# A single token's key and value sums: TensorE products replaced by VectorE folds and a trip through DRAM

**Trace summary.** One profiled execution on the slowest core, in us unless ns is written; L12 is line 12 of the kernel. 1 busy time (PEld: TensorE's weight loads), 2 busy tenths in 40 slices (PEclk: granted clock), 3 DMA queues, 4 the chain that ended last, 5 costly groups with the idle time before them and its releaser, 6 DMA issues.

```text
span 275.5 us, 5424 instructions; the slowest of 8 cores (272.2 to 275.5 us)
## 1 busy us (share of the span) xinstructions
PE 265.3 (96%) x1903; PEld 247.4 (90%) x1903; DVE 144.4 (52%) x266; ACT 89.5 (33%) x174; POOL 36.7 (13%) x38
## 2 busy tenths in 40 slices
PE   7599999999999999999999999999999999999991
PEld 7499999999999879999999999999999999999980
DVE  0256426951404238223672156577677675767575
ACT  2466246330414102000322383422422324242334
POOL 2170332704000006100602300000000000000000
PEclk9779999999999999999999999999999999999997
DMA  6999567500089301999999999999999999999102
GB/s 114 263 299 317 181 195 224 193 4 0 0 228 332 127 2 32 230 347 257 310 308 341 126 103 253 305 333 331 339 329 325 306 316 330 338 332 319 78 2 77
DMA packets 19443, 60.92 MB, mean 221 GB/s; under 512 B 3668, under 2 KB 4184, under 8 KB 19416
## 3 DMA queue, kind: packets, MB, share of 16 engines
q1 hardware_dynamic: 18928, 59.51, 72.5%
q10 hardware_dynamic: 488, 1.06, 2.0%
HBM read 59.44 MB, written 1.12 MB: 220 GB/s over the span
## 4 chain that ended last, share of the span: by engine, by line
PE 94%; DMA 3%; DVE 1%; issue 1%; ACT 1%; ACTq 0%; DVEq 0%
PE ps L1201 37%; PE ps L1282 34%; PE ps L1459 11%; PE ps L1421 5%; DMA ring<-w_kv 3%; PE ps L1352 2%; PE ps L1210 0%; PE ps L1410 0%; PE ps L1379 0%; PE ps L1371 0%; PE ps L1359 0%; PE ps L1370 0%; PE ps L1468 0%; PE ps L1383 0%; PE ps L1393 0%
## 5 line engine op out<-in xcount | busy, mean ns | idle before, releaser
L1282 PE MATMUL ps<-kv_hi,xh_mov 128*128 128x512 f32 x336 | 64.4, 328 | 3.0 <-ACT kv_hi L617 3.0
L1282 PEld LDWEIGHTS ps<-kv_hi,xh_mov 128*128 128x128 f32 x336 | 53.5, 195 | 8.6 <-issue 3.6
L1201 PEld LDWEIGHTS ps<-xn2n,more 128*128 128x128 f32 x368 | 43.0, 191 | 1.0
L1201 PE MATMUL ps<-xn2n,more 128*128 128x129 f32 x368 | 43.1, 274 | 0.0
L1282 PE MATMUL ps<-kv_lo,xh_mov 128*128 128x512 f32 x168 | 36.2, 326 | 0.0
L1282 PEld LDWEIGHTS ps<-kv_lo,xh_mov 128*128 128x128 f32 x168 | 28.5, 193 | 2.6
L1201 PEld LDWEIGHTS ps<-xn2n,ring 128*128 128x128 f32 x240 | 28.0, 191 | 0.6
L1201 PE MATMUL ps<-xn2n,ring 128*128 128x129 f32 x240 | 28.1, 274 | 0.0
L772 ACT ACTIVATE hid_hi<-hid 128x128 fp32r<-128x128 f32 x22 | 6.8, 310 | 55.4 <-DVE hid L1156 50.8
L801 DVE SCALAR_TENSOR_TENSOR kv_lo<-ring,g_mix_c,kv_hi 128x1032 fp32r<-128x1032 f32 (+2 forms) x9 | 10.8, 1208 | 17.3 <-ACT kv_hi L617 17.2
L1118 DVE TENSOR_TENSOR wd_lo<-more,wd_hi 128x1024 fp32r<-128x1024 f32 x12 | 14.7, 1226 | 8.5 <-ACT wd_hi L751 8.5
(11 more groups left out here) (260 smaller groups left out, 366.6 us busy)
## 6 DMA issues: line engine op xcount, KB each, us to landing
more<-w_gu SPq DMA_DIRECT2D x24, 512.0 KB, 16.5
ring<-w_gu SPq DMA_DIRECT2D x20, 512.0 KB, 17.1
more<-w_down SPq DMA_DIRECT2D x12, 512.0 KB, 16.4
ring<-w_down SPq DMA_DIRECT2D x10, 512.0 KB, 17.0
ring<-w_quo SPq DMA_DIRECT2D x8, 512.0 KB, 10.6
ring<-w_kv SPq DMA_DIRECT2D x7, 516.0 KB, 10.0
more<-w_out SPq DMA_DIRECT2D x7, 512.0 KB, 9.7
xh_raw<-x_hist SPq DMA_DIRECT2D x5, 512.0 KB, 6.8
```

What stands on the lines that cost most here:

```text
L1201: ins = pe.matmul(out, w[:, i, :], mov(k), start=begin and i == 0, stop=end and i == len(ks) - 1)
L1282: ins = pe.matmul(out, tokens(j, x, k), c(w[:, k]), start=first and head, stop=last and w is kv_lo)
```

**Timings so far.**

| | before |
|---|---|
| median of 3 executions | 276.02 us |
| the profiled execution | 277.03 us |
| span in its profile, slowest core | 275.5 us |
| PE busy | 265.3 us (96%) |
| DVE busy | 144.4 us (52%) |
| ACT busy | 89.5 us (33%) |
| POOL busy | 36.7 us (13%) |
| chain that ended last, by engine | PE 94%, DMA 3%, DVE 1% |

**Task.**

```python
proj = jnp.einsum('btd,dc->btc', hn, w_in)
q = proj[..., 0:W].reshape(Bx, T, H, dh)
k = proj[..., W:2 * W].reshape(Bx, T, H, dh) * (dh ** -0.5)
v = proj[..., 2 * W:3 * W].reshape(Bx, T, H, dh)
...
C_new = g_end[..., None, None] * C + jnp.einsum('bhs,bhsv,bhsk->bhvk', w_end, vc, kc)
n_new = g_end[..., None] * n + jnp.einsum('bhs,bhsk->bhk', w_end, kc)
```

**Change tried.** VectorE transposes `s_acc` in 32x32 blocks and reduces over 32 in each, keys first and values after; one product with `fold` (ones where the partition is the column modulo 32) adds the four groups of partitions; VectorE transposes the 32x32 result. ScalarE's queue writes it to DRAM (4 KB), and after the broadcast of `rg_all` reads back the values as 512 numbers on each of 128 partitions (256 KB) and the keys as 512 single words, one per partition and head. The sample token's column arithmetic and state update move from behind the head outputs to a place before `C_st` is copied, and wait there for the two reads. The two groups of products with ones are gone. The core of the diff (the step lists, allocations and semaphores are left out):

```diff
@@ scalar
+            act.wait_ge(*at("s_kv_rows"))
+            act.dma_start(s_kv_d.rearrange("a (b q) -> (a b) q", q=Q), s_kv_rows[:]).then_inc(s_kv_out, 16)
             act.wait_ge(kv_done, HT + 1)
             act.wait_ge(*at("g_row"))
             act.dma_start(rows_d, rg_row[:]).then_inc(rows_out, 16)
...
             act.dma_start(rg_all[:], rows_d.rearrange("h r t -> (h r t)").partition_broadcast(P)).then_inc(rows_in, 16)
+            act.wait_ge(s_kv_out, 16)
+            act.dma_start(s_kv[:], s_kv_d[1].partition_broadcast(P)).then_inc(s_kv_in, 16)
+            with nc.allow_non_contiguous_dma(reason="one word per row and head"):
+                act.dma_start(s_k_in[:], s_kv_d[0].rearrange("(h p) -> p h", p=P)).then_inc(s_k_at, 16)
@@ vector, after the last sample_product
+            dve.wait_ge(s_added, KT)
+            dve.transpose(s_turn, s_acc[:, 0:W]).then_inc(ev["s_turned_kv"], 1)
+            dve.wait_ge(*at("s_turned_kv", 1))
+            dve.tensor_reduce(s_kv_fold[:, 0:Q // 2], s_turn.rearrange("p (b t) -> p b t", t=Q), AX.X, ALU.add).then_inc(ev["k_folded"], 1)
+            dve.wait_ge(*at("k_folded"))
+            for a in range(2):
+                dve.transpose(s_turn[:, a * W // 2:(a + 1) * W // 2], s_acc[:, W + a * VG:W + a * VG + W // 2])\
+                   .then_inc(ev["s_turned_kv"], 1)
+            dve.wait_ge(*at("s_turned_kv", 3))
+            dve.tensor_reduce(s_kv_fold[:, Q // 2:], s_turn.rearrange("p (b t) -> p b t", t=Q), AX.X, ALU.add).then_inc(ev["v_folded"], 1)
@@ vector, after r_row
+            dve.wait_ge(*at("s_kv_sum"))
+            dve.transpose(s_kv_rows[:], ps[0:Q, 7, 0:Q]).then_inc(ev["s_kv_rows"], 1)
@@ vector
-            dve.wait_ge(*at("s_k_sum"))
-            dve.tensor_scalar(k_fm[:, :, SAMPLE], ps[:, 6, 0:H], KSCALE, None, ALU.mult).then_inc(ev["s_k_out"], 1)
@@ vector, after unit(U_Q + 3), before the copy to C_st
+            k_s, q_s = k_fm[:, :, SAMPLE], q_fm[:, :, SAMPLE]
+            dve.wait_ge(s_k_at, 16)
+            dve.tensor_scalar(k_s, s_k_in[:], KSCALE, None, ALU.mult).then_inc(ev["s_k_out"], 1)
...
+            dve.tensor_tensor(s_col[:, 3, :], s_col[:, 2, :], q_s, ALU.mult).then_inc(ev["s_nq"], 1)
+            dve.wait_ge(s_kv_in, 16)
+            dve.tensor_tensor(s_kv[:], s_kv[:], along(s_col[:, 0, :], P), ALU.mult).then_inc(ev["s_kv"], 1)
+            dve.wait_ge(*at("s_kv"))
+            dve.wait_ge(*at("s_decayed"))
+            dve.tensor_tensor(C_s[:], C_s[:], s_kv[:], ALU.add).then_inc(ev["s_C"], 1)
@@ tensor, among the core's own key and value products
             kv_tokens((HT,), range(0, OWN_BREAKS[0]), end=False)
+            pe.wait_ge(consts_in, 16)
+            pe.wait_ge(*at("v_folded"))
+            pe.matmul(ps[0:Q, 7, 0:Q], fold, s_kv_fold[:], start=True, stop=True).then_inc(ev["s_kv_sum"], 1)
@@ tensor, before the first own unit
-            pe.wait_ge(s_added, KT)
-            pe.wait_ge(*at("e_rel"))
-            for h in range(H):
-                ins = pe.matmul(ps[:, 6, h:h + 1], s_acc[:, h * P:(h + 1) * P], ones[:, 0:1], start=True, stop=True)
-            ins.then_inc(ev["s_k_sum"], 1)
@@ tensor, before own_unit(U_O + 2)
-            pe.wait_ge(*at("exponent"))
-            pe.matmul(ps[:, WORK_BANK, :].rearrange("p (a c) -> p a c", a=2), ones[:], own_values(s_acc[:, W:KV]), start=True,
-                      stop=True).then_inc(ev["v_spread"], 1)
```

More of the change, by code:

```diff
@@ L98 @@
     "dve_decode_gates": "s_f s_m s_args*3 s_diag",
-    "dve_chunk": "v_by_tok s_k_out k_by_channel cols_out s_bc state_before exponent gend_out q_scaled weighed wv_out",
-    "dve_heads": "den_neg den_max den_inv h_out ubuf_last s_ki s_nf s_n s_nq h_ssq h_mean",
-    "dve_pool": "pool_mean*4 s_win*4 s_pool_mean pooled s_kv s_C",
+    "dve_fold": "s_turned_kv*3",
+    "dve_chunk": "k_folded v_folded s_kv_rows v_by_tok k_by_channel cols_out s_bc s_k_out state_before exponent gend_out q_scaled weighed wv_out",
+    "dve_heads": "s_ki s_nf s_n s_nq s_kv s_C den_neg den_max den_inv h_out ubuf_last h_ssq h_mean",
+    "dve_pool": "pool_mean*4 s_win*4 s_pool_mean pooled",
     "dve_decode": "s_den_neg s_den_max s_den_inv h_scaled s_h s_sq o_gated state_after s_mean chunk_mixed s_hn s_mixed",
@@ L104 @@
     "pe_gates": "own_ssq_sum gates_done prefix_done e_turned m_spread",
-    "pe_chunk": "s_k_sum k_turned cols_turned s_spread outer_done scored num_done outer_own "
-                "v_spread",
+    "pe_chunk": "s_kv_sum k_turned cols_turned s_spread outer_done scored num_done outer_own",
     "pe_decode": "s_den s_num h_turned s_ssq",
@@ L145, in trunk_program @@
     rows_d = nc.dram_tensor("rows_between", [H, 2, P], F32).ap()
+    s_kv_d = nc.dram_tensor("s_kv_between", [2, H * P], F32).ap()
     base = nc.sbuf_base + (-nc.sbuf_base) % 32
@@ L176, in trunk_program @@
     ring = place("ring", [P, NRING, KV])
+    s_turn = nc.alloc_sbuf_tensor_at("s_turn", [P, W], F32, offset=at[0])[:]
     wg_row = place("wg_row", [P, KT, 96 + H], F32R)
@@ L205, in trunk_program @@
     s_sums = place("s_sums", [P, 2, Q])
+    s_kv_fold = place("s_kv_fold", [P, Q])
+    s_kv_rows = place("s_kv_rows", [Q, Q])
+    s_k_in = place("s_k_in", [P, H])
     hist_ssq = place("hist_ssq", [P, HT])
@@ L318, in trunk_program @@
         rows_out, rows_in = sem("rows_written"), sem("rows_in")
+        s_kv_out, s_kv_in, s_k_at = sem("s_kv_written"), sem("s_kv_in"), sem("s_k_at")
         xh_hi, xh_lo, row_ssq = (sem(n) for n in ("xh_hi", "xh_lo", "row_ssq"))
@@ L991, in _ @@
             unit(U_Q + 3)
+            k_s, q_s = k_fm[:, :, SAMPLE], q_fm[:, :, SAMPLE]
+            dve.wait_ge(s_k_at, 16)
+            dve.tensor_scalar(k_s, s_k_in[:], KSCALE, None, ALU.mult).then_inc(ev["s_k_out"], 1)
+            dve.wait_ge(*at("s_k_out"))
+            dve.wait_ge(*at("s_bc"))
+            dve.tensor_tensor(s_col[:, 0, :], k_s, s_bc[:, 0, :], ALU.mult).then_inc(ev["s_ki"], 1)
+            dve.tensor_tensor(s_col[:, 1, :], vec("n0"), s_bc[:, 1, :], ALU.mult).then_inc(ev["s_nf"], 1)
+            dve.wait_ge(*at("s_ki"))
+            dve.wait_ge(*at("s_nf"))
+            dve.tensor_tensor(s_col[:, 2, :], s_col[:, 0, :], s_col[:, 1, :], ALU.add).then_inc(ev["s_n"], 1)
+            dve.wait_ge(*at("s_n"))
+            dve.wait_ge(unit_evac, U_U)
+            dve.tensor_tensor(s_col[:, 3, :], s_col[:, 2, :], q_s, ALU.mult).then_inc(ev["s_nq"], 1)
[4 more added lines that the diff above has]
+            dve.tensor_tensor(C_s[:], C_s[:], s_kv[:], ALU.add).then_inc(ev["s_C"], 1)
             nv = ps[:, 0:2, 0:2 * (P + 1)].rearrange("p a (h v) -> p a h v", v=P + 1)
@@ L1032, in _ @@
                               ALU.mult).then_inc(ev["h_out"], 1)
-            dve.wait_ge(*at("s_k_out"))
-            k_s, q_s = k_fm[:, :, SAMPLE], q_fm[:, :, SAMPLE]
             dve.wait_ge(unit_evac, U_O)
             dve.tensor_copy(ubuf[:, :, BUF:BUF + 1], u_fm[:, :, E - 1:E]).then_inc(ev["ubuf_last"], 1)
[L1038 to L1045, removed]
             dve.wait_ge(*at("h_squared"))
@@ L1066, in _ @@
             dve.tensor_tensor(means[:], means[:], u_fm[:, :, C0:E], ALU.subtract).then_inc(ev["pooled"], 1)
[L1068 to L1073, removed]
             dve.wait_ge(*at("s_den"))
@@ L1304, in _ @@
             kv_tokens((HT,), range(0, OWN_BREAKS[0]), end=False)
+            pe.wait_ge(consts_in, 16)
+            pe.wait_ge(*at("v_folded"))
+            pe.matmul(ps[0:Q, 7, 0:Q], fold, s_kv_fold[:], start=True, stop=True).then_inc(ev["s_kv_sum"], 1)
             pe.wait_ge(*at("lf_sum"))
-            pe.wait_ge(consts_in, 16)
             prefix = ps[:, 6, 0:HT * H].rearrange("p (j h) -> p j h", j=HT)
@@ L1334, in _ @@
             pe.wait_ge(*at("em_row"))
-            pe.wait_ge(*at("s_k_out"))
+            pe.wait_ge(*at("e_rel"))
             for q, row in enumerate((ib_row, em_row)):
@@ L1405, in _ @@
                     pe.wait_ge(*at("weighed"))
-                elif n == U_POOL + 1:
-                    pe.wait_ge(*at("s_kv"))
-                else:
+                elif n > U_POOL + 1:
                     pe.wait_ge(o_evac, H)
```

**Forecast.** The prediction took TensorE to bound the kernel where the change acts, almost without a gap from 92 to 144 us. Its sum was 276.0 - 1.4 (saving) + 6.5 (stall) = 281 us, with a range of 274.2 to 291.

**Effect.** Slower: a run takes 3.3% more time than it did.

| | before | after |
|---|---|---|
| median | 275.99 us | 284.41 us |
| ratio to before, 95% interval | | 1.0328 (1.0299 to 1.0356) |
| profiled execution, its span | 277.03, 275.5 us | 285.83, 284.3 us |
| PE busy | 265.3 us (96%) | 266.5 us (94%) |
| DVE busy | 144.4 us (52%) | 147.1 us (52%) |

A forecast was written before the change was run, and what follows sets the result against it.

The forecast's parts named there:

- either allowance: On the queue behind the gate-row broadcast: 3 to 5 us for the values, then 2 to 6 us for the key words.
- the arrival less 120.3 us: TensorE's stall at the pooling units: 122.16 less 2.5, plus 0.73 of slack, gives about 120.3; arrival near 127 costs 6.5 us.
- the 0.73 us: Slack before VectorE's next wait, after its first copy of a pooling unit at 125.95 us; counted as TensorE's spare time.
- The saving: On TensorE: key sums (0.81 us) and value spread (1.02) dropped, a 32-column product (up to 0.38) gained; 1.4 us off.
- The folds: On VectorE before 94.09 us: about 2.5 us of added folding fits into 8.45 us of idleness.
- The rival: Queue serves both reads by 120 us, not waiting behind the weights; nothing stalls, 274.6 us; no chance of its own given.

**Why the prediction was right, and where its terms were off.**

The main cause of the measured outcome is the place of VectorE's wait for the keys. They came at 126.6 us on the slowest core, and VectorE, which works in program order, stood still for 11.6 us until then. So it copied the first pooling unit out of its bank at 133.4 us instead of 126, and TensorE stood still for 8.23 us. With all folds and transfers kept and only the sample arithmetic moved back to its old places the kernel took 274.27 us against 274.93 before (ratio 0.998, 0.9951 to 1.0009), and the gap was gone on all cores. That takes back the whole loss of 8.4 us.

**The direction and the mechanism held.** The prediction said that the two reads, queued behind the broadcast of the gate rows, would arrive at 124 to 130 us, with 127 likeliest, and that TensorE would stall at the third pooling unit. Over the eight cores they came at 121.9 to 126.6 us, 126.6 on the slowest. It allowed 3 to 5 us for the values and 2 to 6 for the words: the slowest core showed 3.9 and 4.1. That the middle of both came so close is in part luck, since no row stood behind either allowance. In the changed kernel TensorE's gap was 6.6 to 8.8 us on the eight cores; with the read of the words left out it was 2.1 to 4.0, with the read of the values left out 4.9 to 6.6. The Trainium skill, "DMA: Bandwidth & Descriptors", section "🎯 Rules for kernel authors", says that a non-contiguous last dimension becomes one descriptor per element. By that rule, the trace agrees: packets under 512 B rose from 3668 to 4260, 592 more, 512 of which the words alone would need.

**281 us was 3.4 us too low, as three steps were off, all to the same side.** The range of 274.2 to 291 was wide enough to hold no stall at all as well as twice the one it reckoned with, so the measured time inside it says little; the stall in the traces says more.

- The clock was left out. The prediction counted only the stall. After the hole the granted clock was 0.62 for 6.6 us, between its levels of 2.4 and 1.2 GHz, and the third and fourth pooling unit took 6.60 us instead of 4.0: 2.6 us. With 32 products of ones laid into the hole they took 4.09 to 4.16 us on all cores. The Trainium skill, "TensorE: Matmul & The Clock Gate", section "🔬 Part 1: The HAM clock gate (the "warmup" mystery)", says that TensorE falls to half rate when it has been idle; by that rule, the trace agrees on the changed kernel. Not every gap brings the drop: with the read of the words left out a gap of 3.16 us on one core did not.
- The stall was taken as the arrival less 120.3 us, 6.3 us for 126.6. The third unit started 7.15 us later than before. Half of what was missing is VectorE's work: from the arrival to the copy that frees the bank it needed 6.74 us, where the formula had about 6.3. The other half is a misread row. The formula gave TensorE the 0.73 us that VectorE stood idle before its second copy. But that idle time is VectorE's wait for the second unit; the third unit waits for the first copy. It starts 0.56 us behind the start of that copy (133.38 and 133.94 us), so in the kernel before, where the copy started at 125.95 us and the third unit at about 126.8, there was only some 0.3 us to spare.
- The saving was counted whole, 1.4 us. Its size was nearly right: between landmarks the dropped key sums are worth 0.79 us and the dropped value spread 0.86, and the new product with 32 columns costs 0.37, 1.3 us in all. But the key sums and the new product stand ahead of the stall, and the end of the stall is set by a DMA: what is won there TensorE waits longer. Only the 0.86 us behind the stall was kept.

The sum by measured terms on the slowest core is 7.15 + 2.6 - 0.86 = 8.9 us, and the span grew by 8.8.

**The folds cost nothing, as said.** The prediction gave VectorE 2.5 us of folding in 8.45 us of idleness. The timeline of the changed kernel's core 1:

```profile
84.15 0.71 DVE L906 STREAM_TRANSPOSE s_turn<-s_acc 128x512 f32<-128x512 f32 x1
84.96 0.69 DVE L908 TENSOR_REDUCE s_kv_fold<-s_turn 128x16 f32<-128x512 f32 x1
85.76 0.77 DVE L911 STREAM_TRANSPOSE s_turn<-s_acc 128x256 f32<-128x256 f32 x2
86.63 0.69 DVE L914 TENSOR_REDUCE s_kv_fold<-s_turn 128x16 f32<-128x512 f32 x1
...
93.40 0.17 DVE L840 COPY ghist<-ps 128x8 f32<-128x8 f32 x1 [5.18 <-PE ps L1305]
```

The four steps took 3.1 us from the first start to the next work, and 5.18 us of idleness was left ahead of the next gate copy. They were done 10 us before the small product that reads them.

**The rival, that the reads would be served by 120 us and the kernel take 274.6 us**, failed on the arrival: in the changed kernel even the earliest core had its keys at 121.9 us. The saving of 1.4 us that it counted on is close to what the kernel with the moved-back arithmetic shows in the spans of its cores, 1.1 us in the mean, since there the arrival no longer matters.

**What stays open.** In the device time the saving is not parted from none (-0.5% to +0.1%); it is seen in the spans of the cores, 271.21 us in the mean against 272.30. The clock's share is not shown in the device time either: with products in the hole the kernel took 283.49 us (ratio 1.0343, 1.0286 to 1.0401), which doesn't part it from the changed kernel's 284.41, and the spans of its cores, 1.7 us shorter in the mean, come from another timing, in which the kernel before was shorter as well, by up to 1.1 us. It is seen in the durations of the two units, and from the first product with `pt` on both kernels take the same 143.9 to 144.2 us. That another order of the reads on the queue would bring them before 120 us wasn't tried.

**What to carry to other kernels.**

An engine that works in program order and is "idle there anyway" has that idleness only until its next duty. Before a wait for a DMA is put into such a hole, compare the landing, not the idle time, with the latest moment at which the engine must be back at work that frees a buffer; here the hole ended at 122.2 us, TensorE had some 0.3 us to spare behind it, and the data came at 126.6. The same work put behind that duty cost nothing. The Trainium skill, "DMA: Bandwidth & Descriptors", section "🎯 Rules for kernel authors", has a rule for it: issue the DMA early and wait on its semaphore late. The move back to the old places, which gave back the loss of 8.4 us, agrees.

The idle time in front of an instruction says what that instruction's engine waited for, not how late its result may come. To price a delay, find the instruction that needs the result and count from its start; here the difference was 0.73 us against some 0.3.

A saving ahead of a stall that something else ends is not kept, and a stall of TensorE is to be priced with the slower work behind it, here 2.6 us on top of 8.2. A transfer's price is not told by its bytes alone: here 2 KB in single words were the last 4 us, and 256 KB in rows took 1.9 to 3.6 us behind the same broadcast.

**What the runs showed of the hardware that had not been expected.**

- The drop of the clock after a short gap isn't set by the gap's length alone. Without the read of the key words, on the six cores at full clock, gaps of 2.07, 3.65, 3.86 and 3.97 us were followed by two units that took 5.83 to 6.84 us, gaps of 2.28 and 3.16 us by two that took 4.16 us. The granted clock was 0.71 after the gap of 2.07 us and 1.00 after the one of 2.28. What makes the difference is not shown.
- The cost of the drop varied as well: in the changed kernel the two units took 5.59 us on one core, after a gap of 6.72 us, and 6.99 us on another, after 7.06.
- The read of the key words, 2 KB, issued directly behind the 512 KB broadcast of the gate rows on the same queue with the values left out, took 15.3 to 16.9 us from issue to landing. It landed 4.1 to 5.7 us behind the broadcast; the 256 KB of values, issued there without the words, landed 1.9 to 3.6 us behind it.
